# The preceding expert's down projection ahead of an expert's further blocks, in a two-layer mixture-of-experts backbone

## The edit

TensorE: in a step whose expert has further blocks, `Dn(i, q-1)` runs ahead of them, and one small product into a token bank, placed behind them, signals that the slots of w1 and w3 are free. In a step without further blocks `Dn(i, q-1)` stands in the Else branch, behind the same accounting as before. The slot of the preceding w2 is given back behind the blocks in either case. ScalarE (layer 0) and VectorE (layer 1) take the preceding expert's result out of its bank ahead of the blocks. GpSimd's program is the same as before.

```diff
@@ TensorE, more(i, q, count)
                     w = [weight(i, q, k, wait=False) for k in (0, 1)]
                     bank = ps[:, 7, :]
+                    first = isinstance(i, int) and (i, q) == (0, 0)
+                    assert free_due[0] == 0
                     with pe.If(count > 0):
+                        if not first:
+                            Dn(i, q - 1)
                         with pe.Fori(0, count):
...
                             down(weight(i, q, 2), lambda f: HTX[:, f, :], bank).then_inc(x_y_full, 1)
+                        if not first:
+                            used(i, q, (0, 1))
+                            freed(pe.matmul(ps[:, q % 2, 0:CAP], ident, const[:, 0:CAP], start=True, stop=True))
+                    if first:
+                        used(i, q, (0, 1))
+                        return
+                    with pe.Else():
+                        used(i, q, (0, 1))
+                        Dn(i, q - 1)
@@ TensorE, step(i, q, count)
                     more(i, q, count)
-                    used(i, q, (0, 1))
-                    Dn(i, q - 1)
                     used(i, q - 1, (2,))
@@ TensorE, before the steps
                 more(0, 0, c[0])
-                used(0, 0, (0, 1))
@@ ScalarE, one(i, q, count)
                     silu(i, q)
-                    more(q, count)
                     if l == 0:
                         copy_y(i, q - 1)
+                    more(q, count)
```

## The program it belongs to

```python
D_MODEL, N_EXPERTS, TOP_K, D_EXPERT = 1024, 32, 2, 256

def hierarchical_moe(t, wg, bg, we, be, w1, w3, w2):
    ...  # router: combine[n, e] is the weight of expert e for token n, zero for all but 2
    def add_expert(acc, p):
        w1_e, w3_e, w2_e, c_e = p
        hidden = jax.nn.silu(t @ w1_e) * (t @ w3_e)
        return acc + c_e[:, None] * (hidden @ w2_e), None
    y, _ = lax.scan(add_expert, jnp.zeros_like(t), (w1, w3, w2, combine.T.astype(t.dtype)))
    return y
```

## Baseline

| | us |
|---|---|
| median of 3 runs | 1040.85 (1038.17 to 1040.86) |
| the profiled execution, span | 1037.2 |
| TensorE busy | 964.0 (93%) |
| VectorE busy | 359.3 (35%) |
| ScalarE busy | 248.9 (24%) |
| GpSimd busy | 212.6 (21%) |

### Its profile

One profiled execution on the slowest core, in us unless ns is written; L12 is line 12 of the kernel. 1 busy time (PEld: TensorE's weight loads), 2 busy tenths in 40 slices (PEclk: granted clock), 3 DMA queues, 4 the chain that ended last, 5 costly groups with the idle time before them and its releaser, 6 DMA issues.

```text
span 1037.2 us, 17822 instructions
## 1 busy us (share of the span) xinstructions
PE 964.0 (93%) x6167; PEld 612.2 (59%) x6168; DVE 359.3 (35%) x835; ACT 248.9 (24%) x538; POOL 212.6 (21%) x306
## 2 busy tenths in 40 slices
PE   5999999998998799998998899999998999998896
PEld 3444458545887455555555384877886555555652
DVE  4159494554346211110001271136435212222124
ACT  5110002444324122221212250022223111111112
POOL 1008400110000243332332000000003333332310
PEclk9999999999999899998999999999999999999999
DMA  9984545999806699999999989264647998999996
GB/s 355 316 269 169 191 141 207 313 334 381 340 20 227 241 370 406 405 406 406 408 406 407 355 293 351 82 234 137 199 160 272 399 401 303 406 406 404 403 405 253
DMA packets 129081, 315.90 MB, mean 305 GB/s; under 512 B 28891, under 2 KB 59891, under 8 KB 128996
## 3 DMA queue, kind: packets, MB, share of 16 engines
q1 hardware_dynamic: 113200, 295.93, 76.7%
q0 software_dynamic: 10800, 12.72, 3.6%
q10 hardware_dynamic: 4996, 6.09, 1.6%
HBM read 315.07 MB, written 22.31 MB: 325 GB/s over the span
## 4 chain that ended last, share of the span: by engine, by line
PE 72%; DMA 14%; issue 3%; DVE 3%; ACT 3%; SPq 2%; POOL 1%; ACTq 0%; POOLq 0%; DVEq 0%
PE ps L1137 17%; PE ps L941 16%; DMA ring<-in_moe_w 11%; PE ps L993 8%; PE ps L1163 8%; PE ps L951 5%; PE ps L895 3%; PE ps L1109 2%; SPq L709 2%; PE ps L1296 1%; DMA RH<-hrow,sidx_all 1%; PE ps L1147 1%; PE ps L929 1%; PE ps L1347 1%; PE ps L1475 1%
## 5 line engine op out<-in xcount | busy, mean ns | idle before, releaser
L1137 PE MATMUL ps<-ring,RT 128*64 128x256 f32 x2128 | 256.9, 394 | 25.0 <-DMA ring<-in_moe_w 22.2
L1137 PEld LDWEIGHTS ps<-ring,RT 128*64 128x64 f32 x2128 | 162.9, 141 | 94.8 <-issue 25.3
L941 PE MATMUL ps<-RT,ring 128*128 128x512 f32 (+1 forms) x544 | 182.0, 493 | 0.5 <-DVE RT L2333 0.5
L941 PEld LDWEIGHTS ps<-RT,ring 128*128 128x128 f32 x544 | 102.2, 190 | 76.5 <-issue 69.8
L2220 DVE TENSOR_TENSOR RT<-RT,ps 64x256 f32<-64x256 f32 x64 | 27.0, 422 | 268.2 <-ACT RT L1729 268.2
L1163 PE MATMUL ps<-ring,RT 128*64 128x512 f32 x424 | 100.5, 593 | 1.4 <-DVE RT L2226 1.0
L1729 ACT ACTIVATE RT<-ps 64x256 f32<-64x256 f32 x64 | 24.2, 377 | 252.8 <-PE ps L1137 252.8
L2375 DVE SCALAR_TENSOR_TENSOR RAB<-RM,chan,RAB 128x512 f32<-128x512 f32 x120 | 79.7, 749 | 0.0
L2624 POOL DMA_INDIRECT pair_out<-RH,sidx_all x62 | 62.9, 1015 | 55.5 <-POOL sidx_all L2621 52.7
L2600 POOL DMA_INDIRECT RH<-hrow,idx x7 | 8.1, 1155 | 306.6 <-DVE idx L2172 192.4
L2612 POOL DMA_INDIRECT RH<-hrow,sidx_all x56 | 59.2, 1057 | 49.4 <-POOL sidx_all L2609 49.4
(11 more groups left out here) (290 smaller groups left out, 1002.7 us busy)
## 6 DMA issues: line engine op xcount, KB each, us to landing
ring<-in_moe_w SPq DMA_DIRECT2D x358, 512.0 KB, 14.4
ring<-in_w_mod SPq DMA_DIRECT2D x96, 512.0 KB, 9.5
ring<-in_odd_w_in SPq DMA_DIRECT2D x24, 512.0 KB, 9.6
ring<-in_even_w_in SPq DMA_DIRECT2D x20, 512.0 KB, 10.0
ring<-in_even_w_out SPq DMA_DIRECT2D x8, 512.0 KB, 11.3
RAB<-in_moe_w SPq DMA_DIRECT2D x8, 512.0 KB, 7.9
RAB<-pair_out SPq DMA_DIRECT2D x8, 512.0 KB, 6.7
ring<-in_odd_w_out SPq DMA_DIRECT2D x8, 512.0 KB, 4.2
```

Of the source, the lines that this page charges most:

```text
L941: mm = pe.matmul(bank, w[:, c, P * ft:P * (ft + 1)], moving[:, c, :], start=(c == 0), stop=(c == NCH - 1))
L1137: mm = pe.matmul(bank[CAP * k:CAP * (k + 1), 0:BLK], xt(c), w[k][:, BLK * c:BLK * (c + 1)], start=(c == 0), stop=(c == NCH - 1))
```

## Forecast, written ahead of the run

The weight stream, not TensorE, was taken to bound the kernel around the blocks. First block's hole -2.8 us and third block's +1.0 us gave -1.8 us, so 1039.0 us, range 1036.0 to 1042.3 us.

## On the chip

Change in run time: +0.31%.

| | before | changed |
|---|---|---|
| median us | 1039.39 (22 runs) | 1042.92 (22 runs) |
| lowest to highest us | 1036.63 to 1042.81 | 1038.40 to 1047.11 |
| profiled execution, span us | 1037.2 | 1042.5 |

The ratio is 1.0031, with a 95% interval of 1.0019 to 1.0043: 3.3 us slower, between 2.0 and 4.5. The median of before was 1040.85 over the first 3 runs and is 1039.39 over 22. Timed a second time, beside other runs of before, the same changed kernel gave 1.0015 (1.0000 to 1.0030).

What follows compares the result with a forecast made beforehand.

Steps and rivals of the forecast that it cites:

- The weight stream bounds the kernel: Around the three further blocks: time changes only by the stream's two holes, at first and third block; second worth nothing.
- At the first block the down projection fills 2.29 us of waiting: First block, layer 0: filling the gather wait keeps TensorE's full clock, up projection 3.67 instead of 6.51 us, 2.8 us less hole.
- The first block starts no earlier and no later: First block, layer 0: the gather still sets its start, so the down projection ahead adds 0.
- At the third block it costs 1.3 us of delay: Third block, layer 1: only 0.37 us wait to fill, 1.3 us delay, 0.3 us back from the small product; 1.0 us more hole.
- Branches and doubled code cost nothing: TensorE, every step: the branch and doubled code lie where the stream has slack; counted as nothing.
- The forecast's own way to a loss: First block's clock falls anyway, third block's delay remains, 1 us or so of branches and code loading: 1043 us; slower 0.09.

## Looking back

### Why the prediction was wrong

The forecast was 1039.0 us, 1.8 us less than before, and the range ended at 1042.3. Measured was 1042.92, a loss of 3.3 us (2.0 to 4.5). The main cause, so far as it is shown: the down projection now stands between the up projection and the block while the block holds the ring slots of w1 and w3. The block starts later, the slots come back later, and the dry weight stream returns later, at two blocks. It is the order and not the code: with the new order in every step and one copy of the code the ratio was 1.0031 (1.0015 to 1.0048), and with the change's doubled code and branches in the old order 0.9998 (0.9984 to 1.0012). From the start of the step's up projection to the stream's return the new order takes 15.53 to 15.57 us in all seven passes that were profiled; the old order takes 14.33 us at the layer-0 block, in the one profile in which nothing waits there, and 14.76 to 15.35 us at the layer-1 block. That is 1.2 us and, against the mean of the three, 0.5 us, together 1.7 us.

That such path time costs run time is shown by two runs. With the down projection done twice ahead of the blocks the paths grew by 3.4 us and the kernel lost 3.9 us more. With the slots given back behind the block's up projection the paths fell by 5.6 us and the time by 5.7 us, to 1036.8 us. Against the changed kernel's second timing the two are 5.6 and 4.1 us, so the sizes agree with the paths within the intervals of some 2 us and no better. In the traces the layer-1 path is paid one for one: from that step on until nearly all weights were loaded, eight profiles whose paths range from 12.74 to 17.27 us differ by their paths to within 0.4 us.

Point by point:

- *The weight stream bounds the kernel, and only the length of its two holes matters.* Right for the second block, where the stream stayed full at 408 GB/s, and for the hole in layer 1, which counted one for one. In layer 0 it holds up to the end of that layer's weights. Behind them the last rows are scattered and read back, and that part varied by 3.2 us between profiles.
- *At the first block the down projection fills 2.29 us of waiting, keeps TensorE's clock up and so saves 6.51 - 3.67 = 2.8 us.* This step failed. The block's up projection did take 3.67 us, but the down projection was not the reason. In a kernel with the old order, and only the code of the change, it took 3.67 us as well, with nothing ahead of it. There the granted clock was 0.54 from 340 to 346 us and 1.00 after it; in the changed kernel it was 0.50 from 340 to 346 us. The low clock comes once around the start of layer 0's experts. It begins between 335.3 and 339.1 us, in the router ahead of them or right behind it, where TensorE was only partly busy (3.42 of 6.00 us from 334 to 340 us in the changed kernel), in all seven profiles of kernels other than before. In the one profile of before it begins at 351.0 us, behind the 2.29 us of waiting, and fell inside the block (0.51 from 352 to 358 us). When it falls ahead, it slows the first expert's up projection instead (6.14 us in the changed kernel's first profile, where one at full clock takes 3.67). So the 2.8 us were moved, not saved: from the last weight packet ahead of the experts (327.31 us in before) to the stream's return behind the first block it was 36.8 us in before, 35.3 with the code alone, and 39.7 and 36.4 in the two profiles of the changed kernel. The Trainium skill, "TensorE: Matmul & The Clock Gate", section "What's actually happening", says that how many products run at the low clock at a kernel's start varies between runs of one kernel. The traces here show the like in mid-kernel: two profiles of the changed kernel had 0.61 and 1.00 in the same window, 346 to 352 us. Whether the early place of the low clock is chance too, or belongs to every program that isn't the kernel before, one profile of that kernel can't tell.
- *The first block starts no earlier and no later, since its gather sets it.* Wrong for the same reason. With the steps ahead slowed by the low clock, the gather had landed, TensorE had no idle time to fill, and the down projection was a pure delay: the path is 15.55 us in the changed kernel and 14.33 in the old order with the code alone. That term was 0 in the forecast and measured +1.2 us. Both readings came from one profile, in which the low clock and the wait stood in the block.
- *At the third block it costs 1.3 us of delay, less 0.3 us for the shorter product that returns the slots: 1.0 us.* Right in kind, too large. The delay was 1.3 us against that profile, but the gather's wait varied (0.37, 0.78 and 0.94 us in three traces of the old order), and the shorter product gave back more: at the first block the stream returned 1.43 us after the start of the small product (363.15 to 364.58, changed kernel) and 2.02 us after the start of the down projection that did it in the old order (360.95 to 362.97, code alone), 0.6 us and not 0.3. Measured on the whole path: 0.2 to 0.8 us.
- *Branches and doubled code cost nothing.* Right: with them alone the ratio was 0.9998 (0.9984 to 1.0012).

The forecast's own way to a loss, 1043 us, was near in number: the first block's gain gone, the third block's delay left. Its reasons were not what came. It had the clock fall in the block all the same, and 1 us or so for branches and code; the clock fell ahead of the block, the code cost nothing that could be measured, and the delay came twice.

What stays open is the size, and what the kernel before does in most of its runs. The 1.7 us of path lie below the first interval (2.0 to 4.5 us) and inside that of the second timing (1.0000 to 1.0030, up to 3.1 us); the mean of the two ratios is 1.0023, 2.4 us. Single runs of one kernel spread over 5 to 10 us, and no run separated the rest from that spread. The 1.2 us of the first block also compare the new order with the old one where both have the low clock ahead of it. If the kernel before mostly has it inside the block, as in its one profile, this share would be smaller or gone. Its time was the same as with the code alone (ratio 0.9998, 0.9984 to 1.0012), which fits the account and does not prove it.

### What to carry to other kernels

Moving work ahead of a section that holds a scarce buffer lengthens the time that the buffer is held, however useful the work is, except for what it fills of a wait; when a transfer stream has run dry, ask what gives the next buffer back, and put only that work ahead of it. Here giving the slots back as soon as the block's up projection had read them was worth more than either place of the down projection (1036.8 us, ratio 0.9976, 0.9959 to 0.9994), though it is right only where an expert has no second further block. Do not price a stretch at half clock from one profile: see first, in a second trace or kernel, whether the low clock stands in the same place, and don't take a wait that depends on it for a fixed one.

### What the runs showed of the hardware

The slot products are short f16 matmuls in the router. In layer 1's router the signal of the last of them came late (1.4 to 2.1 us behind the product's end in the trace) in every kernel but before. VectorE waited for it in the changed kernel, and did not before; timelines of the changed kernel, then of before:

```profile
796.39 0.32 PE L1046 MATMUL ps<-PR,RM 128*64 128x64 f16 x8 [0.54 <-issue]
...
798.94 0.32 DVE L2198 TENSOR_SCALAR idx<-ps,const 128x96 int32<-128x96 f32 x1 [1.89 <-remote]
```

```profile
792.16 0.65 PE L1046 MATMUL ps<-PR,RM 128*64 128x64 f16 x16 [0.38 <-DVE RM L2163]
...
793.19 0.32 DVE L2188 TENSOR_SCALAR idx<-ps,const 128x96 int32<-128x96 f32 x1
```

The products end at 796.71 us by the trace and the signal is recorded at 798.84, 2.1 us later; in before it follows at once. The kernel with the code alone shows the same (a wait of 1.8 us) and was not slower (0.9998), so it doesn't explain the loss. In layer 0's router too the latest of these signals came 0.5 to 2.9 us late in all seven profiles of the others, and at most 0.02 us late in before. Why a signal comes late, and whether this has to do with the earlier low clock there, was not settled. That two profiles of one kernel can differ by 5.2 us in span, while the path around a block repeats to 0.02 us, was not expected either.
